# Eight of 24 modulation blocks summed by VectorE, and the order of the first loads

**Trace summary.** The page is one execution under the profiler, slowest core; times in us unless marked ns, Lnnn a source line. Parts: engine busy times, 40 slices in busy tenths (PEclk is TensorE's granted clock), DMA queues, the critical chain, the costliest instruction groups (busy, mean ns, idle before and its releaser), DMA issues.

```text
span 3227.4 us, 54438 instructions
## 1 busy us (share of the span) xinstructions
PE 3089.8 (96%) x22670; PEld 2696.5 (84%) x22670; DVE 1917.2 (59%) x2598; ACT 1415.5 (44%) x1994; POOL 244.4 (8%) x203
## 2 busy tenths in 40 slices
PE   7999989899999999999999999999998999999998
PEld 6898978787888888888788889988877888888887
DVE  5475763543755785555555565345667666666666
ACT  4343442433544573444434454343425445444443
POOL 1100321020100110000000230010001000000002
PEclk9999999999999999999999999999999999999999
DMA  6554555546644666777777777763434566656654
GB/s 213 177 159 132 156 177 198 189 157 207 228 153 148 205 191 191 230 253 241 256 246 253 249 242 239 252 187 115 159 104 147 173 205 182 187 180 194 187 177 146
DMA packets 535783, 620.07 MB, mean 192 GB/s; under 512 B 19451, under 2 KB 459926, under 8 KB 534177
## 3 DMA queue, kind: packets, MB, share of 16 engines
q1 hardware_dynamic: 527008, 586.51, 57.7%
q0 software_dynamic: 3344, 23.78, 2.1%
q10 hardware_dynamic: 5184, 6.29, 0.6%
HBM read 608.12 MB, written 8.39 MB: 191 GB/s over the span
## 4 chain that ended last, share of the span: by engine, by line
PE 78%; DVE 4%; ACT 2%; DMA 2%; issue 1%; POOL 0%; SPq 0%; ACTq 0%; DVEq 0%; POOLq 0%
PE psum L591 35%; PE psum L592 18%; PE psum L563 3%; PE psum L566 3%; PE psum L565 3%; PE psum L691 3%; PE psum L1749 2%; PE psum L625 2%; PE psum L627 2%; PE psum L628 2%; DVE wlo L520 1%; DMA wraw<-in_ffn_w 1%; PE psum L675 1%; PE psum L2398 0%; PE psum L1940 0%
## 5 line engine op out<-in xcount | busy, mean ns | idle before, releaser
L513 ACT ACTIVATE whi<-wraw 128x1024 fp32r<-128x1024 f32 (+1 forms) x948 | 977.7, 1033 | 1203.7 <-PE psum L592 455.4
L520 DVE TENSOR_TENSOR wlo<-wraw,whi 128x1024 fp32r<-128x1024 f32 (+1 forms) x948 | 1150.8, 1226 | 559.6 <-ACT whi L513 552.6
L591 PE MATMUL psum<-g,whi 128*128 128x512 f32 x2816 | 1000.9, 397 | 15.8 <-issue 8.2
L591 PE MATMUL psum<-h,whi 128*128 128x512 f32 x2240 | 793.4, 396 | 5.0 <-DVE h L2037 2.4
L592 PE MATMUL psum<-g,wlo 128*128 128x256 f32 x2816 | 788.3, 280 | 0.0
L591 PEld LDWEIGHTS psum<-g,whi 128*128 128x128 f32 x2816 | 530.5, 188 | 162.9 <-issue 25.9
L592 PE MATMUL psum<-h,wlo 128*128 128x256 f32 x2240 | 633.6, 283 | 0.0
L592 PEld LDWEIGHTS psum<-g,wlo 128*128 128x128 f32 x2816 | 530.7, 188 | 0.5
L591 PEld LDWEIGHTS psum<-h,whi 128*128 128x128 f32 x2240 | 421.2, 188 | 122.9 <-issue 21.9
L592 PEld LDWEIGHTS psum<-h,wlo 128*128 128x128 f32 x2240 | 421.7, 188 | 0.2
L563 PE MATMUL psum<-h,whi 128*128 128x256 f32 x1040 | 304.3, 293 | 35.1 <-DVE h L896 22.0
(11 more groups left out here) (468 smaller groups left out, 3368.2 us busy)
## 6 DMA issues: line engine op xcount, KB each, us to landing
wraw<-in_ffn_w SPq DMA_DIRECT2D x256, 512.0 KB, 6.7
wraw<-in_w_in SPq DMA_DIRECT2D x204, 512.0 KB, 4.7
wraw<-in_ada_w SPq DMA_DIRECT2D x192, 512.0 KB, 4.8
wraw<-in_ffn_w_up SPq DMA_DIRECT2D x160, 512.0 KB, 4.5
wraw<-in_w_out SPq DMA_DIRECT2D x64, 512.0 KB, 4.5
wraw<-in_ffn_w_down SPq DMA_DIRECT2D x64, 512.0 KB, 4.6
wraw<-in_xattn_wk SPq DMA_DIRECT2D x32, 512.0 KB, 4.5
wraw<-in_xattn_wv SPq DMA_DIRECT2D x32, 512.0 KB, 4.6
```

What stands on the lines that cost most here:

```text
L513: e.activation(high(i), view(WRAW[i % NR], i), ACT.Copy).then_inc(*hi.up(i))
L520: e.tensor_tensor(low(i), view(WRAW[i % NR], i), high(i).bitcast(F32), SUB).then_inc(*lo.up(i))
L591: e.matmul(both_of(g, j), w_hi[:, kk, s:s + 128], X[:, k, :], start=k == 0, stop=False, skip_group_check=True)
```

**Starting point.**

- time, median of 3: 3231.94 us (3230.67 to 3234.11)
- the profiled execution: 3229.23 us, its span 3227.4 us
- TensorE busy: 3089.8 us (96%)
- VectorE busy: 1917.2 us (59%)
- ScalarE busy: 1415.5 us (44%)
- GpSimd busy: 244.4 us (8%)
- granted TensorE clock: 0.986 of full speed
- read from memory: 608.12 MB, mean 192 GB/s in all
- first 40 us: read and written by DMA: 10.74 MB, mean 268 GB/s, up to 426 GB/s
- of that GpSimd's queue (filters and tables of the second block's convolution): 2.16 MB
- of that ScalarE's queue (x): 2.10 MB

**Task.**

```python
# first block, its end
h = rms_norm(x, norm_ffn_g[l])
x = x + jnp.square(jax.nn.relu(h @ ffn_w1[l])) @ ffn_w2[l]
...
# second block, its beginning
s_lat = jax.nn.silu(c)
s_ctx = jax.nn.silu(c_ctx)
mod = (s_lat @ ada_w[l] + ada_b[l])[:, None, :]
sh1, sc1, g1, sh2, sc2, g2 = jnp.split(mod, N_MOD, axis=-1)
mod_c = s_ctx @ ada_w[l] + ada_b[l]
csh1, csc1, cg1, csh2, csc2, cg2 = jnp.split(mod_c, N_MOD, axis=-1)
```

**Change tried.** Blocks 8, 9, 12, 13, 16, 17, 20 and 21 are no longer multiplied on TensorE. For each of their chunks VectorE takes the two 128 x 512 tiles times one column of the token's vector and adds them up in a buffer (the idle context tile); TensorE then sums it over the partitions with ones. This gives the token's row in both columns. The other eight of blocks 8 to 23 stay on TensorE. The order of the stream changes: `dn0` carries blocks too, every `dn` one chunk behind two of its own (the VectorE blocks), `up1` to `up3` two behind four (the TensorE blocks), and 22 and 23 lie in the key and value products. The last wait for the modulation moves into the attention's side work. At the start the matrices' table is asked for on ScalarE's queue behind x, the engines wait for it later, and GpSimd asks for the filters only when x has landed.

```diff
-WF = 4
+WF = 2
 RSPEC = 0.5
-WC = 4
...
-NA2 = 20
+BY_PE = (10, 11, 14, 15, 18, 19, 22, 23)
...
+        ACM = CX[:, 0:8, :].rearrange("p a t -> p (a t)").rearrange("p (b c n) -> p b c n", b=2, c=2)
...
+                    if n >= NA0 and n not in BY_PE:
+                        summed[len(chunks) - 1] = n, k // 2, PL[name][-1][1]
...
-        woven = plan_ada("ada2", NA0, NA2)
+        woven = plan_ada("ada2", NA0, 22)
         for i in range(4):
-            made(weave(plan(f"up{i}", "ffn_w1", 0, 16, cols(2048 * i, 2048 * i + 2048, 256), "v"), woven if i else iter(()), WF))
-            made(weave(plan(f"dn{i}", "ffn_w2", 16 * i, 16, cols(0, 2048, 256), "v"), woven if i else iter(()), WF))
-        woven = plan_ada("ada3", NA2, 24)
+            made(weave(plan(f"up{i}", "ffn_w1", 0, 16, cols(2048 * i, 2048 * i + 2048, 256), "v"), woven if i else iter(()), 2 * WF, 2))
+            made(weave(plan(f"dn{i}", "ffn_w2", 16 * i, 16, cols(0, 2048, 256), "v"), woven, WF))
...
         def split_lo(e, i):
+            if i in summed:
+                rows_v(e, *summed[i])
             if i not in plain:
...
+            e.dma_start(MT[:, :], A_["mats"]).then_inc(*d_mt.up("all"))
...
+        def side_by_side(e, n, i, before, k0):
+            for k in range(k0 - 2, k0 + 2):
+                q = k % 4
+                x = e.matmul(PSUM[32 * q:32 * q + 32, ada_bank(n), :], SF[:, k:k + 16, :].rearrange("p k m -> p (k m)"),
+                             view(WRAW[(i if q > 1 else before) % NR], i)[:, q % 2, :], start=k < 4, stop=k >= 12)
+            ends = [("chunk", before), ("chunk", i)]
+            x.then_inc(*mm.up(*(ends + [("ada", n)] if k0 == 14 else ends)))
 
...
+        def rows_v(e, n, ci, ids):
+            a, (i, k0, m), before = ACM[:, n % 2, :, :], ids[ci], ids[ci - 1][0]
+            if ci == 0 and n > NA0 + 1:
+                e.wait_ge(*ada.p.at("mod", n - 2))
+            landed(e, i)
+            if ci:
+                e.wait_ge(*ada.v.at("sum", before))
+            for kk in range(2):
+                w, by = view(WRAW[i % NR], i)[:, kk, :], SF[:, k0 + kk, 0:1]
+                if ci == 0:
+                    x = e.tensor_scalar(a[:, kk, :], w, by, None, MUL)
+                else:
+                    x = e.scalar_tensor_tensor(a[:, kk, :], w, by, a[:, kk, :], MUL, ADD)
+            x.then_inc(*ada.v.up(("sum", i)))
+            if ci == 7:
+                e.wait_ge(*ada.v.now())
+                e.tensor_tensor(a[:, 0, :], a[:, 0, :], a[:, 1, :], ADD).then_inc(*ada.v.up(("acc", n)))
+
...
+        def gather_p(e, n, acc):
+            e.wait_ge(*(ada.a.at("mo", n) if n in BY_PE else ada.v.at("acc", n)))
+            for j in range(4):
+                x = e.matmul(PSUM[:, ada_bank(n), 2 * j:2 * j + 2], acc[:, n % 2, 0, 128 * j:128 * j + 128],
+                             CB[:, :] if n in BY_PE else ones[:, 0:2], start=True, stop=True)
+            x.then_inc(*ada.p.up(("mod", n)))
+
+        def mod_p(e, name, acc, weight=None):
+            for n, ids in PL[name]:
+                for ci, (i, k0, m) in enumerate(ids):
+                    if ci == 4 and n > NA0:
+                        gather_p(e, n - 1, acc)
+                    if n in BY_PE:
+                        if ci == 0:
+                            e.wait_ge(*ada.v.at("mod", n - 2))
+                        landed(e, i)
+                        if ci % 2:
+                            side_by_side(e, n, i, ids[ci - 1][0], k0)
+                    yield weight
 
...
-            e.dma_start(MT[:, :], A_["mats"]).then_inc(*d_mt.up("all"))
             for i in range(len(chunks)):
                 j = i - NR
-                if j in plain:
+                if j in summed:
+                    e.wait_ge(*ada.v.at("sum", j))
+                elif j in plain:
...
-            e.wait_ge(*d_mt.at("all"))
-            side = Side(sums_p(e, fn, TM1, False, 0.3), idle(1), spectrum_p(e))
+            side = Side(then(lambda e: e.wait_ge(*d_mt.at("all")), e), sums_p(e, fn, TM1, False, 0.3), idle(1), spectrum_p(e))
...
-            e.wait_ge(*ada.v.at("mod", 23))
-            side = Side()
+            side = Side(idle(2), then(lambda e: gather_p(e, 23, ACM), e))
...
-            extra = ada_v(e, "ada2", lo_to, WA)
+            extra = mod_v(e, "ada2", lo_to, WA)
             for i in range(4):
                 here = extra if i else iter(())
                 side.beside(weave(stream(e, lo_to, 2, PL[f"up{i}"], lambda e, g, q, t, what: up_evac_v(e, i, g, q, t, what),
                                          lambda e, t: up_post_v(e, i, t), xo_carry if i == 0 else None),
-                                  here, WF))
+                                  here, 2 * WF, 2))
                 side.beside(weave(stream(e, lo_to, 2, PL[f"dn{i}"], lambda e, g, q, t, what: add_v(e, f"dn{i}", g, q, t, what), None,
                                          lambda e, ci: ci < 2 and up_post_v(e, i, 14 + ci)),
-                                  here, WF))
-                if i == 3:
-                    made(extra)
+                                  extra, WF))
+            made(extra)
             side.rest()
             side = Side(inner_v(e))
-            extra = ada_v(e, "ada3", lo_to, WA)
...
             ada_first_g(e)
+            e.wait_ge(*d_x0[3].at("all"))
             load_filters(e)
...
-            inn.ended(e)
+            e.wait_ge(*ada.v.at("mod", 23))
```

More of the change, by code:

```diff
@@ L20 @@
 WV = 2
-WF = 4
+WF = 2
 RSPEC = 0.5
-WC = 4
+WC = 8
 RNA = 2.2
@@ L159, in part, with weave @@
         yield next(steps)
-def weave(main, extra, per):
+def weave(main, extra, per, times=1):
     n = 0
@@ L168, in weave @@
         if n % per == 0:
-            for other in islice(extra, 2):
+            for other in islice(extra, times):
                 yield other
@@ L309, in build @@
         SMX = new("sm4", [P, 8, 4])
-        MO4 = TM[:, 2:4, :].rearrange("p a t -> p (a t)")
         s5, new = scope()
@@ L339, in build @@
         TMX = new("tmx", [P, 4, T])
-        MO2 = FT[:, 0:2, :].rearrange("p a t -> p (a t)")
         s7, new = scope()
@@ L396, in build @@
         fills = count("fills")
-        chunks, blocks_made, plain = [], [], set()
+        chunks, blocks_made, plain, summed = [], [], set(), {}
         def chunk(w, k0, k, m, c0, n):
@@ L443, in build @@
         woven = plan_ada("ada1", 0, NA0)
-        made(weave(plan("xk", "xattn_wk", 0, 16, cols(0, 2048, 256), "v"), woven, WK))
-        made(weave(plan("xv", "xattn_wv", 0, 16, cols(0, 2048, 256), "a"), woven, WV))
+        made(weave(plan("xk", "xattn_wk", 0, 16, cols(0, 2048, 256), "v"), woven, WK, 2))
+        made(weave(plan("xv", "xattn_wv", 0, 16, cols(0, 2048, 256), "a"), woven, WV, 2))
         made(woven)
@@ L449, in build @@
         made(plan("xo", "xattn_wo", 0, 16, cols(0, 2048, 256), "v", 2))
-        woven = plan_ada("ada2", NA0, NA2)
+        woven = plan_ada("ada2", NA0, 22)
         for i in range(4):
-            made(weave(plan(f"up{i}", "ffn_w1", 0, 16, cols(2048 * i, 2048 * i + 2048, 256), "v"), woven if i else iter(()), WF))
-            made(weave(plan(f"dn{i}", "ffn_w2", 16 * i, 16, cols(0, 2048, 256), "v"), woven if i else iter(()), WF))
-        woven = plan_ada("ada3", NA2, 24)
+            made(weave(plan(f"up{i}", "ffn_w1", 0, 16, cols(2048 * i, 2048 * i + 2048, 256), "v"), woven if i else iter(()), 2 * WF, 2))
+            made(weave(plan(f"dn{i}", "ffn_w2", 16 * i, 16, cols(0, 2048, 256), "v"), woven, WF))
+        woven = plan_ada("ada3", 22, 24)
         for name, c in (("k2c", 1024), ("v2c", 2048), ("k2x", 1024), ("v2x", 2048)):
-            made(weave(plan(name, "w_in_2", 0, 16, cols(c, c + 1024, 256), "a"), woven, WC))
+            made(weave(plan(name, "w_in_2", 0, 16, cols(c, c + 1024, 256), "a"), woven, WC, 2))
         made(plan("q2", "w_in_2", 0, 16, cols(0, 1024), "a"))
@@ L668, in ada_bank @@
         def ada_bank(n):
-            return 6 + n % 2 if NA0 <= n < NA2 else 1 + 2 * (n % 2)
+            return 6 + n % 2 if n >= NA0 else 1 + 2 * (n % 2)
+        def side_by_side(e, n, i, before, k0):
[5 more added lines that the diff above has]
+            x.then_inc(*mm.up(*(ends + [("ada", n)] if k0 == 14 else ends)))
         def ada_p(e, name, mo, weight=None):
@@ L713, in ada_a, with modulation_v @@
             gathered(PL[name][-1][0])
+        def modulation_v(e, n):
+            e.wait_ge(*ada.p.at("mod", n))
+            e.tensor_tensor(MOD[:, 4 * n:4 * n + 4, :], PSUM[:, ada_bank(n), 0:8].rearrange("p (n c) -> p n c", c=2),
+                            bc(cols_of("ada_b", 4 * n, 4), 2, [P, 4, 2]), ADD).then_inc(*ada.v.up(("mod", n)))
         def ada_v(e, name, lo_to, weight=None):
[L716 to L719, removed]
             for n, ids in PL[name]:
@@ L724, in ada_v @@
                     if ci == 6 and n > PL[name][0][0]:
-                        modulation(n - 1)
+                        modulation_v(e, n - 1)
                     yield weight
```

(85 more changed lines are left out.)

**Predicted.** TensorE was taken to set the pace, with 78% of the chain of waits that ended last. The sum was 3231.9 - 32 (products) - 3.5 (start) + 2 (VectorE delay) = 3198 us, range 3187 to 3214 us.

**Outcome.** The kernel now needs 1.5% less time.

The kernel after takes 3184.97 us (median, 3182.79 to 3186.59) against 3231.31 us before. The ratio is 0.9854, 95% interval 0.9834 to 0.9873: 46 us less, between 41 and 54. The two profiled executions have spans of 3184.8 and 3227.4 us, 42.6 us apart.

A forecast was written before the change was run, and what follows sets the result against it.

The forecast's parts named there:

- Products taken off TensorE: Modulation products between the feed-forward's products: eight blocks leave TensorE at 4.0 us each, about 32 us off the path.
- Gathers: The blocks' column sums on TensorE, four small products each, stay, now gathering what VectorE has summed.
- VectorE's sums fit, with 2 us of delay: Second products: VectorE has 75 us of work in about 93 us; splits and evacuations behind sums cost 2 us.
- The start: First loads: filters' 2.16 MB and the tables no longer share transfers with x; 3 to 4 us gained.
- The strongest way to slower: Second products: sums awaiting late weight chunks hold splits and TensorE, costing 45 us, time 3243 us; slower given 0.06.

**Why the time came out below the forecast.**

**The main cause of the measured outcome**, 46 us less (interval 41 to 54): eight of the modulation's blocks no longer take TensorE's time, and VectorE has room for them. With the modulation's part of the change alone the kernel took 3199.26 us, 33 us less than before (29 to 37). The rest is mainly the start, the new order of the first loads: alone it gave 3221.95 us, 9.4 us less (6.5 to 12.6). The two make 42 us; whether the 4 us up to 46 are anything, the intervals do not tell.

**Products taken off TensorE, forecast 32 us: right.** It came from the products' 3% of the chain, 4.0 us for each of 24 blocks. The timeline shows 1.08 us for a pair of chunks, 4.32 us a block, 34.6 us for eight. Between two rounds of the feed-forward's products the trace shows 8.8 us less for the two blocks that left. The kernel with all sixteen late blocks on TensorE and the chunks in pairs took 3217.26 us, 32 us more than the changed one, some 9 us on either side.

**Gathers (TensorE's small products that add a block's row over the partitions) stay, in the forecast at no change: right.** Each still delays TensorE by 0.81 us.

**VectorE's sums fit, with 2 us of delay: the room was right, and a delay of about this size is there, but the sums' length does not make it.** The forecast had 0.70 us an operation; the trace has a median of 744 ns for the 112 that multiply and add, and 478 ns for the 16 that only multiply. VectorE took on 95 us, and the idle time before its splits between 1240 and 1900 (after: 1850) us went from 156.0 to 9.4 us. Between 1085 and 1910 us TensorE waited for VectorE 2.4 us before and 5.8 us after, 3.4 us more (2.8 us with the start alone changed, 4.6 us with the modulation alone). With each sum over 8 columns instead of 512, the others left out, the time was 3186.99 us, no different within some 10 us, and these waits were still 5.4 us; with the same blocks on TensorE, two chunks behind four, they were 1.3 us. So the delay comes with the move to VectorE and its order, and not from how many columns a sum has; which of the two makes it stays open. The Trainium skill, "VectorE: DVE Perf Modes", in the section on the perf-mode tier table, says that an fp32 tensor_scalar from SBUF runs at twice the rate of tensor_tensor. The trace agrees in direction, with a ratio of 1.4: 478 ns for the TENSOR_SCALAR and 692 ns for the TENSOR_TENSOR, both 128x512. A fixed part in each would keep the ratio below two; the 267 ns of a multiply-and-add over 8 columns say that there is one.

**The start, forecast 3 to 4 us: this is the step that failed, and it was mis-sized, not wrong in kind.** It measured 9.4 us. The forecast had seen that the filters' 2.16 MB shared the transfers with x, and then put 3 to 4 us on it without working them out from a row. The filters' queue took 16.8% of 16 engines' first 40 us, 6.7 us, and in the first 20 us these engines were 93% busy; the first chunk of weights could be late by about as much. GpSimd's wait for x alone, so that the filters come behind it, gave 3223.45 us, 7.1 us less (4.2 to 10.0), and TensorE's first product at 15.5 us instead of 22.0. The table behind x and its later waits brought the first product to 13.5 us, 8.5 us earlier than before, close to the 9.4 us that came off the time. The Trainium skill, "DMA: Bandwidth & Descriptors", in the section on queues, rings and completion order, says that a DMA engine takes the queues it has work for in turn, packet by packet. What the traces show fits this: with three queues in flight ScalarE had its first weights at 17.5 us, and with GpSimd's queue alone held back at 11.0 us, though they were asked for at 1.7 us both times.

**The strongest way to slower, a late chunk that holds the splits behind a sum, for 45 us: did not occur.** The splits wait less than before, and TensorE's waits for VectorE between 1085 and 1910 us are 5.8 us in all.

**The last wait for the modulation, not in the forecast:** TensorE no longer waits for the last block before the attention's first product. I estimate 1.3 us for it.

**What the forecast left out: the order.** In the feed-forward's second products the changed kernel puts one modulation chunk behind two of the product, where it was two behind four. The same order with all blocks on TensorE took 3338.78 us, 108 us more than before. A chunk for TensorE holds its buffer until its partner has come; one for VectorE is free after its own sum. So the new order gives nothing by itself, and blocks on TensorE cannot bear it. Whether it is better or worse than two behind four for the blocks that VectorE sums, no run shows.

The range of 3187 to 3214 us missed the time by 2 us. The start's missing 6 us are three times that. With the terms as measured, 34.6 us for the products, 9.4 us for the start and 1.3 us for the last wait, less 3.4 us of delay, the sum is 42 us, the same as the two halves measured alone; it would have been inside the range. The 4 us from there to 46 are within the intervals and have no cause shown.

**What to carry to other kernels.**

Here a transfer that nobody waited for yet delayed one that was waited for, while the DMA engines were 93% busy. The share of the DMA engines' time that its queue took, 6.7 us, was a good price for it: 7.1 us were measured (4.2 to 10.0). So work out this share, and ask for such a transfer behind what the first product needs. Work moved from the engine that sets the pace to one with idle time is priced by its pitch on the first (the delay of the next instruction), as long as the other still waits for the first before most of its critical steps: here 34.6 us by the pitch, 32 us by the runs. When raw chunks share a ring of buffers, count how many useful chunks are in it while the slowest to be freed is held; a change of who frees a chunk changes which orders are possible.

**What the runs showed that was not expected.**

One modulation chunk behind two of the product, instead of two behind four, cost 122 us with the same instructions on TensorE (3338.78 against 3217.26 us). From pair to pair it took 16.5 us in the mean instead of mostly 12.4 or 13.2 us, and TensorE waited 71 us in all for the weights' low parts between 1195 and 2030 us; with two behind four the trace has no such wait in the feed-forward. The granted clock fell with it, to 0.93 to 0.99 in stretches of 100 us in the feed-forward, where it was 1.00 with two behind four (1.00 is 2.4 GHz; a mean below it has time at 1.2 GHz in it); in those stretches TensorE was busy 87 to 95% instead of 99 to 100%.

Here the idle stretches came first from the buffers; what the clock added to them I did not separate.

The last modulation block also had a small cost of its own. In the kernel before, TensorE waited for it before the attention's first product. Timeline before:

```profile
2103.31 1.06 PE L691 MATMUL psum<-wraw,sf 128*32 128x512 f32 x8
...
2105.10 1.05 PE L675 MATMUL psum<-comb,ft 128*128 128x2 f32 x8 [0.72 <-ACT ft L705]
2106.19 0.17 DVE L718 TENSOR_TENSOR mod<-psum,pk 128x8 f32<-128x8 f32 x1 [3.67 <-PE psum L675]
...
2106.41 0.39 PE L563 MATMUL psum<-g,whi 128*128 128x256 f32 x1 [0.26 <-DVE mod L718]
```

and after:

```profile
2064.99 1.07 PE L678 MATMUL psum<-wraw,sf 128*32 128x512 f32 x8
...
2065.99 0.38 PE L566 MATMUL psum<-g,whi 128*128 128x256 f32 x1
```

From the last pair to the next product it was 3.1 us and is 1.0 us. Part of the 2.1 us is the gather, 0.81 us by its pitch above, which now stands a little later; I estimate the other 1.3 us for the waits, too little for a run of its own to show.
